# Gate and up projections of a feed-forward by seven block products instead of eight, in an fp32 encoder trunk

**Profile.** The page is one execution under the profiler, slowest core; times in us unless marked ns, Lnnn a source line. Parts: engine busy times, 40 slices in busy tenths (PEclk is TensorE's granted clock), DMA queues, the critical chain, the costliest instruction groups (busy, mean ns, idle before and its releaser), DMA issues.

```text
span 2932.7 us, 35502 instructions
## 1 busy us (share of the span) xinstructions
PE 2832.7 (97%) x15130; PEld 2626.5 (90%) x15130; DVE 1023.1 (35%) x1996; ACT 801.4 (27%) x1406; POOL 956.7 (33%) x432
## 2 busy tenths in 40 slices
PE   8999999989899999999999999998899999999998
PEld 7999999878678999999889999997799789999997
DVE  4221111569964121111522111117766461211113
ACT  4211121345443111121321211123344232112211
POOL 3322332359542322232332322233210233223222
PEclk9999999999999999999999999999999999999999
DMA  4121122111012112121121212120001112111221
GB/s 159 65 65 65 51 72 72 58 58 44 29 37 74 63 65 72 44 86 58 58 71 58 73 58 72 44 86 34 33 27 30 65 52 78 65 58 58 72 66 50
DMA packets 49261, 179.39 MB, mean 61 GB/s; under 512 B 5456, under 2 KB 5968, under 8 KB 49104
## 3 DMA queue, kind: packets, MB, share of 16 engines
q1 hardware_dynamic: 49104, 177.12, 17.5%
HBM read 173.95 MB, written 3.15 MB: 60 GB/s over the span
## 4 chain that ended last, share of the span: by engine, by line
PE 86%; DVE 10%; ACT 1%; issue 1%; POOL 1%; DMA 0%; POOLq 0%; SPq 0%; ACTq 0%; DVEq 0%
PE ps L754 28%; PE ps L755 28%; PE ps L756 28%; DVE y L1251 1%; PE ps L837 1%; DVE ps L1331 1%; DVE x L1245 1%; DVE y L1236 1%; DVE xn L1300 1%; POOL pacc L743 1%; DVE pair L1277 1%; PE ps L955 0%; PE ps L822 0%; ACT junk L1047 0%; POOL w_lo L720 0%
## 5 line engine op out<-in xcount | busy, mean ns | idle before, releaser
L720 POOL TENSOR_TENSOR w_lo<-w_stage,w_hi 128x1024 fp32r<-128x1024 f32 x311 | 739.9, 2398 | 1722.5 <-ACT w_hi L1008 1722.5
L754 PE MATMUL ps<-xn,w_hi 128*128 128x384 f32 x3072 | 1033.4, 336 | 11.2 <-POOL w_lo L720 5.5
L755 PE MATMUL ps<-xn,w_hi 128*128 128x384 f32 x3072 | 1029.4, 335 | 0.0
L756 PE MATMUL ps<-xn,w_lo 128*128 128x384 f32 x3072 | 1029.2, 335 | 0.0
L754 PEld LDWEIGHTS ps<-xn,w_hi 128*128 128x128 f32 x3072 | 579.0, 188 | 15.9 <-issue 7.8
L755 PEld LDWEIGHTS ps<-xn,w_hi 128*128 128x128 f32 x3072 | 579.2, 189 | 1.7
L756 PEld LDWEIGHTS ps<-xn,w_lo 128*128 128x128 f32 x3072 | 579.1, 188 | 0.0
L1021 ACT ACTIVATE act_out<-ps 128x384 f32<-128x384 f32 x176 | 86.6, 492 | 1516.7 <-PE ps L756 1516.7
L1226 DVE TENSOR_TENSOR ps<-act_out,ps 128x384 f32<-128x384 f32 x176 | 99.0, 562 | 1121.6 <-ACT act_out L1021 1121.6
L754 PE MATMUL ps<-w_hi,hid 128*128 128x512 f32 x1056 | 411.6, 390 | 0.0
L756 PE MATMUL ps<-w_hi,hid 128*128 128x512 f32 x1056 | 411.4, 390 | 0.0
(11 more groups left out here) (154 smaller groups left out, 2252.5 us busy)
## 6 DMA issues: line engine op xcount, KB each, us to landing
w_stage<-weights SPq DMA_DIRECT2D x311, 512.0 KB, 4.5
g_pre<-rows SPq DMA_DIRECT2D x7, 512.0 KB, 5.4
x<-x_in SPq DMA_DIRECT2D x6, 512.0 KB, 8.1
g_post<-rows SPq DMA_DIRECT2D x6, 512.0 KB, 5.6
y_out<-x SPq DMA_DIRECT2D x6, 512.0 KB, 2.6
rope<-rope_in SPq DMA_DIRECT2D x1, 384.0 KB, 14.6
lat_g<-rows SPq DMA_DIRECT2D x1, 192.0 KB, 3.2
vec<-vectors SPq DMA_DIRECT2D x1, 144.0 KB, 14.2
```

Source lines behind the costliest of these rows:

```text
L720: pool.tensor_tensor(w_lo[:, s, :], w_stage[:, s, :], w_hi[:, s, :].bitcast(F32), ALU.subtract).then_inc(w_split, 1)
L754: pe.matmul(out, a[0], m[0], start=start, stop=False)
L755: pe.matmul(out, a[0], m[1], start=False, stop=False)
L756: return pe.matmul(out, a[1], m[0], start=False, stop=stop)
```

**Starting point.**

- median of 3 runs: 2936.3 us (2934.6 to 2939.1)
- the profiled execution: 2934.5 us, span 2932.7 us
- granted TensorE clock, mean: 0.986
- TensorE busy: 2832.7 us, 97%
- VectorE, ScalarE, GpSimd busy: 35%, 27%, 33%
- gate/up matmuls of 384 columns: 3 x 3072 (768 of the 9216 are the convolution's)
- down matmuls of 512 columns: 3 x 1056
- weight units split: 311

**Computes.**

```python
def swiglu(x, w_gate, w_up, w_down):
    return (jax.nn.silu(x @ w_gate) * (x @ w_up)) @ w_down
```

**Modification.** The first four chunks of each feed-forward (`PLAIN`) are computed as before. The other 18 are taken in pairs. For a pair, gate (g = 0) and up (g = 1) are each a product of a 2 x 2 block matrix of weights (two halves of the input features by two chunks) and one of inputs (halves of the features by halves of the tokens, A11 to A22), and are computed by the Winograd form of Strassen's scheme: seven products (`PRODUCTS7`), each of 4 feature blocks x 3 matmuls of 384 columns, in three PSUM banks in turn (`PAIR_BANKS`), instead of eight.

- Inputs: four sums of input blocks, S1 to S4, are made once per feed-forward. `block_sum` is 16 steps on VectorE of 128 x 1536 numbers each (high parts, low parts, their sum, low part of the sum) and four ScalarE copies. They are placed in the opening and behind the first eight down steps of the first block. S2 and S3 lie where x lay; so x is written to DRAM after it has been normalised (`spill`, ScalarE's queue; the first feed-forward has it in DRAM already) and read back after the last product that uses S3 (`reload`, six transfers of 512 KB on ScalarE's queue). S4 replaces block A21 of `xn`.
- Weights: a group of two chunks loads two units and takes four slots; VectorE forms the differences T1 to T4 (`weight_sums`: four operations of 512 columns), and 3.5 units are rounded and split, by ScalarE and GpSimd as before. The ring is used in two halves of four slots, one group in each.
- Outputs: VectorE adds the seven products up (seven additions of 384 columns per group); for up it also multiplies with the gate and makes the low parts; ScalarE copies product 0 to SBUF, takes four silus for gate and copies four high parts for up.
- Blocks are 4, 2, 4, 4, 4, 4 chunks. Down units hold one half of the output columns of two chunks, and down steps go through all tiles of one half and then the other, except in the last block.
- The convolution's back transposes, silus and copies go by halves of a tile, with a semaphore each. `add_scaled` waits for the reload of x.
- The number of loaded units is unchanged.

```diff
-FFN_BLOCKS = ((0, 3), (3, 3), (6, 4), (10, 4), (14, 4), (18, 4))
+FFN_BLOCKS = ((0, 4), (4, 2), (6, 4), (10, 4), (14, 4), (18, 4))
+PLAIN = 4
...
+            for c0, n in FFN_BLOCKS:
+                for c in range(c0, c0 + n, 2):
+                    if c < PLAIN:
+                        turn = group([("column", b, c + k, g) for k in range(2) for g in range(2)])
+                    else:
+                        for g in range(2):
+                            SUM_NO[len(SLOT)] = len(SUM_NO)
+                            turn = group([("pair", b, c, g, k) for k in range(4)], 2, (0, 2, 3, 1))
+                turn = group([("row", b, c, h) for h in range(2) for c in range(c0, c0 + n, 2)], 4,
+                             (0, 1, 2, 3) if n == 4 else (2, 3, 0, 1))
...
+PRODUCTS7 = (("A11", "B11"), ("S2", "T2"), ("A12", "B21"), ("S3", "T3"), ("S1", "T1"), ("A22", "T4"), ("S4", "B22"))
+PAIR_UNIT = {"B11": (0, 0), "B21": (0, 1), "T3": (1, 0), "B22": (1, 1), "T1": (2, 0), "T2": (2, 1), "T4": (3, 0)}
+PAIR_BANKS = ((0, 1, 2), (3, 6, 7))
+PAIR_OUT = ((2, 2, 0, 1), (4, 5, 1, 0), (5, 6, 0, 0), (6, 7, 1, 1))
+SUM_STEPS = [(1, "h"), (1, "l"), (1, "s"), (3, "h"), (3, "l"), (3, "s"), (1, "p"), (2, "h"),
+             (2, "l"), (2, "s"), (3, "p"), (2, "p"), (4, "h"), (4, "l"), (4, "s"), (4, "p")]
+SUMS_READY = {i: SUM_STEPS.index((i, "p")) + 1 for i in range(1, 5)}
...
+                first = max([i for i in SUM_NO if i <= u], default=-9)
+                need = range(u, u + 4) if kind == "sums" else (() if u < first + 4 else (u,))
+                if any(before(i) is not None and (before(i) not in self.free_at or self.clock < self.free_at[before(i)]
+                                                  + (ahead if LOADED[i] else 0.0)) for i in need):
                     break
-                if u >= RING and self.clock < self.free_at[before(u)] + ahead:
-                    break
-            self.add(0.0, "split", u)
-            self.split += 1
+            self.add(0.0, kind, u)
+            self.task += 1
...
+    def products(b, c, g):
+        m, u = len(s.pairs), UNIT["pair", b, c, g, 0]
+        s.pairs[b, c, g] = m
+        for i in range(7):
+            s.weights(until=u + (0, 2, 2, 2, 2, 3, 3)[i])
+            s.add(2.08, "pair", b, c, g, i, m)
+            for k, last in ((0, 2), (2, 4), (3, 5), (1, 6)):
+                if i == last:
+                    s.free(u + k, "pair", 7 * m + i + 1)
+            if (c, g, i) == (CHUNKS - 2, 1, 3):
+                s.add(0, "reload", b)
+            s.weights()
...
+            if len(order) == 8 and i >= 4:
+                for k in range(2):
+                    s.add(0, "block_sum", b, 2 * (i - 4) + k)
...
+                for c in range(max(c0, PLAIN), c0 + nc, 2):
+                    for g in range(2):
+                        products(b, c, g)
                 if n < len(FFN_BLOCKS) - 1:
-                    for t in range(TILES):
-                        for h in range(2):
-                            down(b, n, t, h)
+                    for h in range(2):
+                        for t in range(TILES):
+                            down(b, n, t, h, TILES * h + t)
+                            if n == 0 and TILES * h + t < 8:
+                                s.add(0, "block_sum", b, 8 + TILES * h + t)
...
+            one, op, two = {1: ("21", ALU.add, "22"), 2: (1, ALU.subtract, "11"), 3: ("11", ALU.subtract, "21"),
+                            4: ("12", ALU.subtract, 2)}[i]
+            hi, lo = raw_sums[i][:, 0], raw_sums[i][:, 1]
+            if part == "h":
+                return lo, block(one, 0), block(two, 0), op
+            if part == "l":
+                return hi, block(one, 1), block(two, 1), op
+            if part == "s":
+                return lo, lo, hi, ALU.add
+            return sums[i][:, 1], lo, sums[i][:, 0].bitcast(F32), ALU.subtract
...
+            def winograd(b, c, g, i, m):
+                u, (a, w) = UNIT["pair", b, c, g, 0], PRODUCTS7[i]
+                unit_, column = PAIR_UNIT[w]
+                if i == 0:
+
+                    pe.wait_ge(pair_done if g else gate_done, 4 * (m // 2))
+                pe.wait_ge(w_split, u + (1, 3, 3, 3, 3, 4, 4)[i])
+                if a[0] == "S":
+                    pe.wait_ge(sum_step, 16 * FFNS.index(b) + SUMS_READY[int(a[1])])
+
+                if i == 3:
+                    pe.wait_ge(pair_first, m + 1)
+                elif i == 5 and g:
+                    pe.wait_ge(pair_done, 4 * (m // 2) + 1)
+                elif i >= 4:
+                    pe.wait_ge(pair_sum, 7 * m + i - 3)
+                for k in range(4):
+                    mm = mm3(ps[:, PAIR_BANKS[g][i % 3], 0:HALF], unit(u + unit_, column * WIDE + k * P, P),
+                             [input_block(a, j, k) for j in range(2)], k == 0, k == 3)
+                mm.then_inc(pair_full, 1)
+
...
+                s, n, first = SLOT[u], unit_columns(u), sum_group(u)
+                if first is None or u == first:
+                    act.wait_ge(w_loaded[s], 16 * LOADS[u])
+                else:
+                    act.wait_ge(w_sum, 4 * SUM_NO[first] + (0, 3, 2, 4)[u - first])
+                act.activation(w_hi[:, s, 0:n], w_stage[:, s, 0:n], ACT.Copy).then_inc(w_rounded, 1)
...
+            def winograd(b, c, g, i, m):
+                no = m // 2
+                if i == 0:
+                    act.wait_ge(pair_full, 7 * m + 1)
+                    if m > 0:
+                        act.wait_ge(pair_sum, 7 * m)
+                    act.activation(first_p[:, :], ps[:, PAIR_BANKS[g][0], 0:HALF], ACT.Copy).then_inc(pair_first, 1)
+                elif i in (2, 4, 5, 6):
+                    o = (2, 4, 5, 6).index(i)
+                    _, n, chunk, half = PAIR_OUT[o]
+                    if g == 0:
+                        act.wait_ge(pair_sum, 7 * m + n)
+                        act.activation(gates[o], gates[o], ACT.Silu).then_inc(gate_done, 1)
+                    else:
+                        act.wait_ge(pair_prod, 4 * no + o + 1)
+                        act.activation(hid[:, 0, hid_chunk(c) + chunk, cols(half)], ps[:, PAIR_BANKS[1][i % 3], 0:HALF],
+                                       ACT.Copy).then_inc(pair_hi, 1)
...
+            def reload(b):
+                act.wait_ge(pair_full, 7 * work.pairs[b, CHUNKS - 2, 1] + 4)
+                for t in range(TILES):
+                    act.dma_start(x[:, t, :], (x_kept if b > 0 else x_in)[toks(t), :]).then_inc(x_loaded[t], 16)
...
+            def weight_sums(u):
+                n, (b1, b2, t12, t4) = 4 * SUM_NO[u], [w_stage[:, SLOT[u + i], :] for i in range(4)]
+                for i in range(2):
+                    dve.wait_ge(w_loaded[SLOT[u + i]], 16 * LOADS[u + i])
+                    wait_free(dve, u + 2 + i)
+                dve.tensor_tensor(t12[:, 0:WIDE], b2[:, 0:WIDE], b1[:, 0:WIDE], ALU.subtract).then_inc(w_sum, 1)
+                dve.wait_ge(w_sum, n + 1)
+                dve.tensor_tensor(t12[:, WIDE:], b2[:, WIDE:], t12[:, 0:WIDE], ALU.subtract).then_inc(w_sum, 1)
+                dve.tensor_tensor(b2[:, 0:WIDE], b2[:, WIDE:], b2[:, 0:WIDE], ALU.subtract).then_inc(w_sum, 1)
+                dve.wait_ge(w_sum, n + 2)
+                dve.tensor_tensor(t4[:, 0:WIDE], b1[:, WIDE:], t12[:, WIDE:], ALU.subtract).then_inc(w_sum, 1)
+            def winograd(b, c, g, i, m):
+                no = m // 2
+                def bank(k):
+                    return ps[:, PAIR_BANKS[g][k % 3], 0:HALF]
+                def summed(out, other):
+                    dve.tensor_tensor(out, bank(i), other[:, :], ALU.add).then_inc(pair_sum, 1)
+                def out_of(o):
+                    return bank(PAIR_OUT[o][0]) if g else gates[o]
+                def times_gate(o):
+                    if g:
+                        dve.wait_ge(pair_sum, 7 * m + PAIR_OUT[o][1])
+                        dve.wait_ge(gate_done, 4 * no + o + 1)
+                        dve.tensor_tensor(out_of(o), gates[o], out_of(o), ALU.mult).then_inc(pair_prod, 1)
+                def low(o):
+                    if g:
+                        _, _, chunk, half = PAIR_OUT[o]
+                        at_ = hid_chunk(c) + chunk
+                        dve.wait_ge(pair_hi, 4 * no + o + 1)
+                        dve.tensor_tensor(hid[:, 1, at_, cols(half)], out_of(o), hid[:, 0, at_, cols(half)].bitcast(F32),
+                                          ALU.subtract).then_inc(pair_done, 1)
+                if i == 6:
+                    low(2)
+                if i > 0:
+                    dve.wait_ge(pair_full, 7 * m + i + 1)
+                if i == 1:
+                    dve.wait_ge(pair_first, m + 1)
+                    summed(r_sum[:, :], first_p)
+                elif i == 2:
+                    if g == 0:
+                        dve.wait_ge(pair_prod, 4 * no)
+                    summed(out_of(0), first_p)
+                    times_gate(0)
+                elif i == 3:
```

(30 more changed lines are left out.)

**Effect.** Faster: a run takes 2.8% less time than it did.

| | before | after |
|---|---|---|
| median, us | 2935.5 | 2852.9 (2850.0 to 2853.8) |
| profiled execution, its span, us | 2934.5, 2932.7 | 2852.35, 2850.6 |
| mean granted clock of TensorE | 0.986 | 0.981 |

The ratio is 0.9715, with an interval from 0.9698 to 0.9732: 83 us less, against a forecast of 2855. The sum of the prediction was -81.4; the span shrank by 82.1.

The account below looks back on a forecast made before the run. TensorE, busy 97% of the span, was taken as the bound. Terms -149.4 + 13 + 12 + 6 + 32 + 8 - 3 = -81.4 from 2934.5 gave 2853, median 2855 us; range 2805 to 2905.

Parts of the forecast that it names:

- 864 matmuls: Paired gate and up chunks: seven products replace eight, removing 864 matmuls of 384 columns at 0.173 us, -149.4 us.
- weight chain: Inside blocks of four chunks, the third weight split reaches the next group's product 1 late: 16 x 0.8 = +13 us.
- start of the down steps: First down step after products waits for the third output's low part: 0.6 x 5 blocks x 4 = +12 us.
- block of two chunks: Its down steps of 1.36 us wait because weight differences fall between its evacuations: 1.5 x 4 = +6 us.
- first block: sums and slow clock: VectorE's input sums and GpSimd's splits exclude each other, delaying evacuations, +32 us; the hole can lower the clock, +8 us.
- transfers, banks, order: x's write-out and reload, PSUM bank waits, and the new order of blocks and down steps: costed at 0.
- tail of the convolution: With halves, a tile's first down step can start after half of the wait: -3 us (0 to -5).
- rival D: Products of 12 matmuls with up to three waits miss the 0.173 spacing; 0.16 us lost at each, 2934 us; chance 0.03.
- Rival B: Weights late everywhere: splits 1 us later at 36 to 72 groups, +36 to +72, 2891 to 2927 us; chance 0.11.
- walked on to step 9: First block: alternating GpSimd splits and VectorE sums delay evacuations, followed to down step 9: loss 8 us, 8 x 4 = +32.
- Rival A: VectorE's extra work stays hidden: the first block costs 12 instead of 40, 2827 us; chance 0.20.
- Rival C: GpSimd's splits hold VectorE's weight differences: one 2.4 us hit at each of 72 groups, +173, 3028 us; chance 0.06.

Follow-up runs that it names:

- eight_products: Changed kernel with each group's first product made twice in the same bank, so a group has 96 matmuls again instead of 84; 2985.6 us, ratio 1.0166.
- Experiment 3: Changed kernel with VectorE's weight differences planned one product earlier, behind product 0 instead of product 1; 2835.0 us, ratio 0.9654.
- experiment 1: Also spelled late_splits: changed kernel with no weight work planned behind the first eight down steps of each feed-forward; 2839.8 us, ratio 0.9671.
- shift_late: Changed kernel with six input sums in the opening, ten behind down steps 0 to 9, no weight splits behind the first eight; 2818.4 us, ratio 0.9599.
- best_differences_vector: shift_late with VectorE's weight differences also planned one product earlier; 2805.7 us, ratio 0.9555.
- experiment 9: Changed kernel with each convolution down step waiting for both halves of its tile again, smaller operations kept; 2850.2 us, one run.
- spread_sums: Changed kernel with ten input sums in the opening, none behind down steps 0 to 3, six behind down steps 4 to 9; 2839.5 us, ratio 0.9667.

**Why the prediction was right, and where it wasn't.**

| term, us | forecast | measured |
|---|---|---|
| 864 matmuls | -149.4 | -149.4 at a spacing of 0.173 |
| weight chain | +13 | +13.7 |
| start of the down steps | +12 | +12.8 |
| block of two chunks | +6 | +5.9 |
| first block: sums and slow clock | +32 and +8 | +32.2 together (waits 23.2) |
| transfers, banks, order | 0 | no wait shown |
| tail of the convolution | -3 | -1.4 |
| not forecast, most of it outside the feed-forwards | 0 | +3.5 |
| sum | -81.4 | -82.7 (-82.1 by the spans) |

- **The sum is closer than its terms, and that is luck.** The first block was forecast 8 us too dear; 3.5 us that no term held, 1.6 of the tail that didn't come and 1.5 in the two chain terms made up for most of it. The mechanisms held, except for the tail's; the size that failed is the first block's.
- **What goes.** TensorE was the bound and stayed it. That products of 12 matmuls with several waits each keep the old spacing (against rival D) is read from 200.92 to 205.07, and eight_products put the same number of matmuls back for 133 us.
- **Weight chain.** The walk gave 0.7 us late in up groups and 0.1 in gate groups; 0.71 and 0.15 were measured, in 16 places each. The match is partly luck, since two errors cancel: the lateness on the handover is 0.41 to 0.49, and the restart adds the rest. Experiment 3 shows that it is this chain: with its first link earlier, it goes. Rival B (late everywhere) had no ground: 0 of the other 40 groups waited.
- **Start of the down steps.** 0.6 at 20 places was forecast. VectorE makes the two low parts from 238.42 to 239.63, behind the last product, and TensorE restarts on them (in order of time):

```profile
239.06 0.34 PE L903 MATMUL ps<-xn,w_lo 128*128 128x384 f32 x1
239.73 0.47 PE L901 MATMUL ps<-w_hi,hid 128*128 128x512 f32 x1 [0.33 <-issue]
240.03 0.40 PE L902 MATMUL ps<-w_lo,hid 128*128 128x512 f32 x1
```

0.67 + 0.30 against 0.17 + 0.23 for the spacing, with rounding 0.58, at 16 places, and 0.85, 0.83, 1.17 and 0.58 at the four that end a feed-forward, where GpSimd's w_lo is the releaser. The term fits, but its cause was only read: no run changed the order of the low parts.
- **First block.** The mechanism was right (exclusion, 1.76 against 3.3 to 3.8 in experiment 1), and so was the size of the first wait: 5.4 forecast, 5.63 measured, and 2 us of slow clock forecast where it cost 1.9 to 2.6. The step that failed is "walked on to step 9 the loss is 8 us": behind the first wait I had more of them, from down step 3 on, 2.6 us in all. They did not come. TensorE's slow stretch (from 103.26 on) gave VectorE time to catch up, and beside the sums at 106.95 and 109.22 there was no split: ScalarE's rounding sat behind its copy of an input sum, which waited for VectorE (10.9 us idle in the trace), so GpSimd had nothing to split until 111.25. I had let ScalarE run freely. This is read from the trace; no run tried it. The term was mis-sized by 8 us, the wait and the slow clock together: 32.2 where I had 40.
- **Rival A** (VectorE's work hidden) named the share of 35% as its ground. Its 12 us for the first block fall between what late_splits kept (about 22) and shift_late (near 0): not this kernel's state, but a version of it.
- **Rival C** (slower by collisions of the differences) needed one hit per group. The spread of the first of the four (ns: shortest, median, longest):

```profile
L1461 DVE TENSOR_TENSOR w_stage<-w_stage x72: 681/682/693, 92.3 to 2782.1; 128x512 f32<-128x512 f32 x72
```

The longest of all 288 differences is 695 ns, and 696 in experiment 3: not one was held. In best_differences_vector 8 of 288 are (up to 2129 ns), and it has the lowest time all the same: a hit once in a while is not a hit in every group.
- **Tail of the convolution.** Half the size, and for half of that another cause (experiment 9). The long wait behind the convolution's matmuls (co, L1661) reads 9.2 us here and 7.5 before and in most of the other runs; but from the first of these matmuls to the end of the wait it is 167.6 us against 166.9 before. The longer wait is mostly matmuls that ended earlier, and the difference is 0.7.
- **Data movement.** Costed at 0: x's reload takes 7.4 us to land where I took 4.5, and no wait for it stands in the lists of TensorE, VectorE or GpSimd. ScalarE's splits wait 12.0 us for weight loads in all, less than the 49.7 of the earlier trace rows. This was read from the trace and not tried by a run.
- **What no term held.** 13.7 + 12.8 + 5.9 + 32.2 - 1.4 = 63.2 of the 66.7 us of excess. Of the 3.5 left, 0.7 is the convolution and the wait behind it. Another 2.2 are slow matmuls ahead of the convolution: from 574 to 578 us 14 of them run at a granted clock of 0.50, behind a wait of 3.3 us, where the kernel before runs on at 1.00 behind the same wait and falls once, not twice. In the variants 4 to 13 matmuls are slow at that place. The rest is open.

**What to carry to other kernels.**

When a fast algorithm takes multiplications off the engine that bounds, the saving is exact and easy; what has to be planned is the order of the small additions, above all which long two-input VectorE operations stand in front of an evacuation and which GpSimd work runs beside them. Here the forms of the same algorithm lie between 2853 and 2806 us by order alone (a few us of that are differences where the code is the same), more than half of the gain that the first form brought. An engine at 56% can be the one that holds up the bound; look at the queue in front of the operation that releases it, not at its share.

**What the runs showed of the hardware that I had not expected.**

- **A short wait costs more than the profile prints.** A bracket of 0.41 us costs 0.68 to 0.71, one of 0.33 costs 0.58: a restart widens the next distance too (0.28 instead of 0.173; 0.30 instead of 0.227). Count from start to start.
- **The clock falls after a hole of 3.6 us already, and for how long differs from place to place.** After the four holes of 5.6 us 8, 10, 12 and 11 matmuls are slow; after the four of 3.6 us in late_splits 12, 6, 6 and 7; after the four of 3.2 to 3.4 us in spread_sums 13, 7, none and 8. So one place doesn't price a hole. The seven waits for w_lo, up to 1.9 us long, I didn't follow in the clock.
- **The exclusion holds GpSimd as well as VectorE**: three splits in 10.50 us instead of 7.2, and a difference of 1.29 us in 2.81. The engine that is held passes the delay to all that is queued behind it, which is how an evacuation from PSUM, which takes 0.68 us beside a split (at 102.53) as without one, came 5 us late.
